# Prompt attention scores: one plain float32 product in place of three products of high and low parts

### Which function is being tuned?

```python
SEQ = 1024; HEAD_DIM = 64; N_ATT_HEADS = 8
ATT_BRANCHES = ((128, 1), (512, 4), (2048, 16))
...
    s = jnp.einsum('brcqhd,brckhd->brchqk', qb, kw).astype(F32) * (HEAD_DIM ** -0.5)
    ...
    p, lse = _masked_softmax(s, valid[None, None, :, None])
    o = jnp.einsum('brchqk,brckhd->brcqhd', p, vw.astype(F32))
...
    att = _combine(outs, lses).reshape(B, S, ATT_WIDTH)
```

### What was edited?

Queries (scaled) and keys are copied from PSUM as plain float32, and each score is one float32 product for each head, the heads in the two row halves. The three float32r products, the low parts of queries and keys and the semaphore for them are gone; TensorE waits for ScalarE's two copies.

```diff
-        q_hi, q_lo, k_hi, k_lo = (st.sb(n, [P, S], F32R) for n in ("qhi", "qlo", "khi", "klo"))
+        qT, kT = (st.sb(n, [P, S]) for n in ("qT", "kT"))
...
-                            for a, (x, y) in enumerate(((q_hi, k_hi), (q_hi, k_lo), (q_lo, k_hi))):
-                                for h in range(2):
-                                    mm = pe.matmul(banks(ps, 2 * h, 2)[:, c:e], x[head(h), q * P:(q + 1) * P],
-                                                   y[head(h), c:e], start=(a == 0), stop=(a == 2))
+                            for h in range(2):
+                                mm = pe.matmul(banks(ps, 2 * h, 2)[:, c:e], qT[head(h), q * P:(q + 1) * P],
+                                               kT[head(h), c:e], start=True, stop=True)
...
-                    pe.wait_ge(split_done, 2 * (2 * i + s) + 2)
+                    pe.wait_ge(taken, 2 * (2 * i + s) + 2)
...
-                        act.mul(q_hi[:], banks(ps, 0, 2), SCALE).then_inc(hi_done, 1)
+                        act.mul(qT[:], banks(ps, 0, 2), SCALE).then_inc(taken, 1)
...
-                        act.copy(k_hi[:], banks(ps, 2, 2)).then_inc(hi_done, 1)
+                        act.copy(kT[:], banks(ps, 2, 2)).then_inc(taken, 1)
...
-                    def low_parts(s):
-                        dve.wait_ge(hi_done, 2 * (2 * i + s) + 1)
-                        dve.scalar_tensor_tensor(out=q_lo[:], in0=banks(ps, 0, 2), scalar=SCALE, in1=q_hi[:].bitcast(F32),
-                                                 op0=ALU.mult, op1=ALU.subtract).then_inc(split_done, 1)
-                        dve.wait_ge(hi_done, 2 * (2 * i + s) + 2)
-                        dve.tensor_tensor(k_lo[:], banks(ps, 2, 2), k_hi[:].bitcast(F32), ALU.subtract).then_inc(split_done, 1)
-
-                    if s == 0:
-                        low_parts(0)
...
-                    if s == 0:
-                        low_parts(1)
```

More of the change, by code:

```diff
@@ L646, in stage_prompt_attention @@
         waited = st.sb("waited", [P, 1])
-        rope_in, bias_in, roped, heads_free, turned, hi_done, split_done = (st.sem(n) for n in (
-            "rope_in", "bias_in", "roped", "heads_free", "turned", "hi_done", "split_done"))
+        rope_in, bias_in, roped, heads_free, turned, taken = (st.sem(n) for n in (
+            "rope_in", "bias_in", "roped", "heads_free", "turned", "taken"))
         made, scored, neg_done, exp_done, inv_done, prob_done, prob_turned, probT_done, pv_done, mix_hi_done = (
```

### What did one profiled run look like?

How to read it: one execution, slowest core, us unless ns; L and a number is a source line. 1 busy time by engine, 2 the same in 40 slices (tenths; PEclk the granted TensorE clock), 3 DMA queues, 4 the chain that set the end, 5 groups by cost and what they waited for, 6 DMA issues and landing times.

```text
span 1882.5 us, 22629 instructions
## 1 busy us (share of the span) xinstructions
PE 1565.3 (83%) x8460; PEld 1222.7 (65%) x8460; DVE 874.3 (46%) x1591; ACT 401.3 (21%) x637; POOL 369.8 (20%) x208
## 2 busy tenths in 40 slices
PE   3699999958784835665798999999999999999992
PEld 1577777736564624444686777777777777777771
DVE  5711001026665754222247266666555555556634
ACT  1200000026663110222223211111111111111121
POOL 0200000010004400000045322222222222222245
PEclk7799999968897655888899999999999999999996
DMA  7744443141105046789611211111111101111011
GB/s 290 266 164 172 143 155 132 68 145 59 56 0 161 2 84 189 210 250 271 222 56 45 67 45 45 32 35 45 45 45 45 45 28 39 45 45 45 23 56 73
DMA packets 107052, 185.40 MB, mean 98 GB/s; under 512 B 6985, under 2 KB 56777, under 8 KB 102706
## 3 DMA queue, kind: packets, MB, share of 16 engines
q1 hardware_dynamic: 94722, 161.55, 27.0%
q10 hardware_dynamic: 12272, 23.07, 3.6%
HBM read 160.05 MB, written 24.54 MB: 98 GB/s over the span
## 4 chain that ended last, share of the span: by engine, by line
PE 36%; issue 6%; DVE 4%; POOL 4%; ACT 2%; DMA 0%; POOLq 0%; DVEq 0%; ACTq 0%
PE ps L2213 19%; PE ps L2256 15%; PE ps L2187 1%; POOL res L1790 1%; POOL res L1850 1%; DVE back_h_lo L2031 1%; PE ps L2296 1%; DVE res L2049 1%; DVE back_row_f L2056 1%; POOL back_zrow L1794 0%; ACT back_sq_l L1986 0%; DVE res L2152 0%; POOL res L1861 0%; ACT back_pos L1918 0%; ACT back_h_hi L1902 0%
## 5 line engine op out<-in xcount | busy, mean ns | idle before, releaser
L2031 DVE TENSOR_TENSOR back_h_lo<-back_pos,back_h_hi 128x512 fp32r<-128x512 f32 x64 | 67.3, 1051 | 301.2 <-ACT back_h_hi L1902 299.0
L2213 PE MATMUL ps<-mix_hi,back_w_hi 128*128 128x512 f32 x512 | 205.1, 401 | 0.6
L2213 PE MATMUL ps<-mix_lo,back_w_hi 128*128 128x512 f32 x512 | 203.4, 397 | 0.0
L2213 PE MATMUL ps<-mix_hi,back_w_lo 128*128 128x512 f32 x512 | 203.2, 397 | 0.0
L2049 DVE TENSOR_TENSOR res<-res,back_row_f 128x512 f32<-128x512 f32 x224 | 196.3, 876 | 0.0
L2256 PE MATMUL ps<-back_w_hi,back_h_hi 128*128 128x512 f32 x448 | 177.6, 396 | 20.9 <-DVE back_row_f L2056 15.4
L2256 PE MATMUL ps<-back_w_hi,back_h_lo 128*128 128x512 f32 x448 | 174.6, 390 | 0.0
L2256 PE MATMUL ps<-back_w_lo,back_h_hi 128*128 128x512 f32 x448 | 174.6, 390 | 0.0
L582 PE MATMUL ps<-inp_whi,z_hi 128*128 128x512 f32 x384 | 153.5, 400 | 11.1 <-DVE inp_wlo L542 9.6
L2056 DVE TENSOR_TENSOR back_row_f<-ps,back_gate_f 128x512 f32<-128x512 f32 x224 | 152.6, 681 | 13.0 <-PE ps L2256 9.5
L582 PE MATMUL ps<-inp_wlo,z_hi 128*128 128x512 f32 x384 | 150.7, 392 | 0.0
(11 more groups left out here) (335 smaller groups left out, 2662.2 us busy)
## 6 DMA issues: line engine op xcount, KB each, us to landing
back_w_raw<-in_w_ff SPq DMA_DIRECT2D x32, 1024.0 KB, 5.3
inp_room<-in_w_ada SPq DMA_DIRECT2D x16, 1024.0 KB, 5.4
proj<-inp_row ACTq DMA_DIRECT2D x54, 256.0 KB, 2.2
K<-in_cache_k SPq DMA_DIRECT2D x48, 256.0 KB, 8.2
cache_V<-in_cache_v SPq DMA_DIRECT2D x48, 256.0 KB
mod_w<-in_w_ada SPq DMA_DIRECT2D x8, 1024.0 KB, 12.4
x<-in_w_in ACTq DMA_DIRECT2D x16, 512.0 KB, 5.7
inp_room<-in_w_ada_f SPq DMA_DIRECT2D x8, 1024.0 KB, 5.0
```

What stands on the lines that cost most here:

```text
L2031: dve_.tensor_tensor(h_lo[s][:, j, cols], pos[u % 2][:], h_hi[s][:, j, cols].bitcast(F32), ALU.subtract).then_inc(h_ready, 1)
L2213: mm = pe.matmul(ps[:, u, :], w[:, k, j * P:(j + 1) * P], z[:, k, rows], start=(k == 0 and a == 0), stop=(k == KT - 1 and a == 2))
```

### How long did it take before?

| | |
|---|---|
| device time, median of three | 1890.38 us |
| the profiled execution: its own time, its span | 1884.26 us, 1882.5 us |
| TensorE busy, VectorE busy, ScalarE busy (whole span) | 1565.3, 874.3, 401.3 us |
| 412 to 448 us, in the first pass: TensorE, VectorE, ScalarE busy, granted clock | 31.17, 25.08, 21.78 us, 0.77 |
| 448 to 490 us: the same | 33.60, 28.31, 25.77 us, 0.92 |
| 490 to 530 us: the same | 30.21, 27.79, 24.66 us, 0.87 |
| 530 to 567 us: the same | 30.03, 23.84, 22.98 us, 0.91 |

### What happened to the run time?

About level: a run takes 0.49% more time than it did.

The change makes the kernel slower: 1898.8 us (median of 8 runs, 1893.44 to 1902.76) against 1890.11 us (8 runs, 1881.70 to 1894.99), a ratio of 1.0049 with a 95% interval of 1.0026 to 1.0072; the medians differ by 8.7 us. The profiled execution took 1893.44 us, with a span of 1891.6 us; before it was 1884.26 and 1882.5 us.

What follows compares the result with a forecast made beforehand. It took the score products on the attention loop's path as the bound: 17 us for longer scores plus about 3 for the clock, less 2.4 for low parts, about 18 slower: 1908 us, range 1898 to 1929.

Steps and rivals of the forecast that it cites:

- The scores are on the path, so their length reaches the end: Attention stage: VectorE idled 23.7 us ahead of the maximum, 23.5 for scores; what the stage loses the kernel loses.
- Row halves overlap in float32 too: Attention scores: the second record of one head overlaps the first of the other, as 0.24 us float32r pairs run side by side.
- heads in series: Score products: without row-half overlap, each head costs 0.22 us per 128 columns; about 38 us slower, 1928; no separate chance.
- The turns' rate: Score products at most 0.14 us each, heads side by side: 5.0 us against 6.5 per head pair, kernel 1882; faster 0.05.
- A record costs 0.44 us for 512 columns: Score products: a plain float32 product leaves two records, each 0.11 us for 128 columns and 0.44 for 512.
- A lone pair takes three steps: Attention scores, 512 columns: 1.32 us against 0.72; about 10.8 against 6.5 per head pair, 17 us more for four.
- The low clock adds about 3 us, in the first pass: First head pair of the attention stage: mean granted clock of 0.77 adds about 3 us to the loss.
- The low parts give back 2.4 us at the start of two passes: Start of two of four head pairs: VectorE's last low part, 1.217 us, stood ahead of the first score; 2.4 us return.

Runs made afterwards that it cites:

- the six experiments: Six follow-up kernels: second head's scores left out, plain products in tiles 0 to 4 or 5 to 7 only, low parts back, spare products in either kernel; 1886.59 to 1914.1 us.
- the large tiles changed: Kernel before, with one plain float32 product in place of three only for query tiles 5 to 7 (768 to 1024 columns); 1901.77 us, ratio 1.0058.

### Why was the prediction right in direction and twice too large?

The main cause, measured: for 512 columns of both heads the plain float32 products take 0.86 us where the three float32r products took 0.70, and the scores lie on the attention loop's path. With the granted clock held at full in both kernels by spare products, the attention stage of the changed kernel took 167.21 us against 163.27, 3.9 us more; without that, 179.92 against 172.24, 7.7 more. So about half of the stage's loss came through the clock, which stayed at half for about 61 us instead of 48. Each stage time is one execution. The kernel lost 8.7 us between the medians (interval 4.9 to 13.6).

- *The scores are on the path, so their length reaches the end.* Right. VectorE's wait for them grew by about 13 us, and the stage's 7.7 us are most of the 9.1 us by which the profiled spans differ.
- *Row halves overlap in float32 too.* Right. With the second head's products left out, the block of the last query tile took 1.98 us instead of 1.99. The price of heads in series, 38 us, fell with that. The turns' rate, at most 0.14 us per 128 columns, fell too: plain products take 0.86 for 512, so 0.21. The Trainium skill, "TensorEngine Tiling (Array Packing)", section Key Properties, says that different tiles of the array can work in parallel; the trace agrees, with 1.98 us for one head and 1.99 for two.
- *A record costs 0.44 us for 512 columns.* Right: two records and 0.86 us for a product of 512 columns, so 0.43 each. The Trainium skill, "FP8 and Floating Point Precision", section TensorE Precision Notes, gives true float32 four passes through the array; the trace agrees, with 0.86 us against 0.213 for one pass of 512 columns, if a pass takes one column per clock at 2.4 GHz (an estimate).
- *A lone pair takes three steps, 1.32 us against 0.72, so a pass loses 4.3 us and four passes 17.* This is the step that failed. I let the second head start only beside the first head's second record. In fact the heads start together and a lone pair takes two steps: 1.06 us from its start to the next turn with the clock at full, start-up included. At full clock the score blocks of a pass took 9.4 us against 8.1, 1.3 more and not 4.3; in four passes 5.1, not 17. The trace of the kernel before could have told: at half clock two turns, which run one after the other, took 0.69 us, and a lone pair of value products, one for each head in the column halves and four records in all, 0.70:

```profile
417.90 0.69 PE L727 MATMUL ps<-ident,att_prob 128*128 128x128 f32 x2
418.52 0.70 PE L735 MATMUL ps<-att_probT,att_v 128*64 128x128 f32 x4
```

- *The low clock adds about 3 us, in the first pass.* The size was near, by luck: the price came from the first pass, and the place was wrong. Holding the clock at full took 9.0 us off the kernel before and 12.7 off the changed one, so the clock accounts for 3.7 us of the difference, as far as one execution of each shows. In the profiled pair it came from passes 2 and 4 above all, whose low stretches were 14 us instead of 7; at half clock a tile of 512 columns also loses more, 0.43 us (2.01 against 1.58 from its start to the next turn), where at full clock it loses 0.17 (1.06 against 0.89). The changed kernel with the low parts put back had fewer microseconds at half (54 against 61), so the products alone don't fix this part; how much it varies between executions of one kernel no run shows.
- *The low parts give back 2.4 us at the start of two passes.* Right: 1.27 us at the first pass and 1.48 at the third. VectorE's other savings in the stage shortened nothing that shows.

The runs give, in the stage: 5.1 us for the score blocks at full clock, 2.5 back at the two starts, and about 1.3 more at full clock, most of it where TensorE waited longer for VectorE's normalised probabilities (in the first pass 1.70 and 1.19 us against 1.22 and 0.59, in the second 1.18 against 0.59). That is the 3.9, and the clock's 3.7 bring it to 7.6 or 7.7. Why those waits grew wasn't tried. That the range held the time is luck in part: 1898.8 us is 0.8 above its low end of 1898, which no row had set, and the interval of the loss reaches below it. Without the clock's 3.7 us, which the prediction placed elsewhere, the time would have been about 1895, outside.

### What carries over to other kernels?

One plain float32 product isn't cheaper than three float32r products because it is one instruction: price both by their columns (0.86 us against 0.70 for 512 here, but 0.42 against 0.48 for a tile of 128), and count what is saved at the ends (waits for low parts) apart. Before pricing two products that share the array, look for rows in which the same kind of pair stands alone, since a run of overlapped pairs doesn't tell whether the first and last overlap. Where TensorE idles for microseconds at the start of a loop, read the granted clock there first: holding it was worth more in the stage (9.0 us) than the change itself cost (7.7), though in the kernel's time the gain stayed within the noise.

### What did the runs show of the hardware that I had not expected?

Work that adds no result made the attention stage shorter: with spare products in TensorE's idle places the granted clock stayed at 1.00, and the stage of the kernel before went from 172.24 to 163.27 us. The reverse held too: leaving out one head's score products made the stage longer, 192.68 us against 179.92, with about 92 us at half clock against 61. The busy share in the trace doesn't show why; TensorE's busy time even rose, from 148.72 to 163.35 us, with 96 records fewer.

Stages that the change doesn't touch moved by as much as the effect. From the end of the attention stage to the first product of the output projection it was 338.0 us before and 339.3 after, but 343.6 to 349.4 in the six experiments. Most of that lies in the sample attention, which waits for cached keys: the DMA totals from the start of its loads to its end, before and with the large tiles changed, were

```profile
DMA packets 20239, 37.95 MB, mean 223 GB/s; under 512 B 1680, under 2 KB 2033, under 8 KB 20232
```

```profile
DMA packets 20233, 37.92 MB, mean 204 GB/s; under 512 B 1680, under 2 KB 2056, under 8 KB 20225
```

for nearly the same megabytes, in stretches of 170 and 186 us. Why the loads are slower in some kernels or executions wasn't tried and stays open. It is the reason to read effects of a few microseconds from their own stage here, not from the kernel's time. How long a low stretch of the clock lasts in one execution (7, 10 or 14 us in the second pass) stays open too.
